# A transformer pair on one core: a split issued later, a table loaded in four pieces, whole-width sums in three more norms

## The chip, the cores and the metric

The kernel runs on one core of one Trainium2 chip. The metric is the device time of one execution in microseconds (us), as the median of several executions.

## The reference, cut to what matters

Two blocks follow each other on 256 tokens (272 with 16 meta tokens in the first) of width 1024, all in float32. The first: a gated feed-forward network (FF 2816), a token mixer with two kinds of attention, another feed-forward network. The second: a mixer made of a causal convolution with a layer norm and of a retention, cross-attention on a memory of 256 rows, a squared-ReLU network (4096), and a last norm. What the change touches is this:

```python
def rms_norm(x, g):
    ms = jnp.mean(xf * xf, axis=-1, keepdims=True)
    return xf * lax.rsqrt(ms + EPS) * g

h = h + 0.5 * swiglu(rms_norm(h, ffn1_norm), ffn1_w_in, ffn1_w_out)   # N_F1
h = h + token_mixer(rms_norm(h, mix_norm), ...)                       # N_MIX
...
mu = jnp.mean(yf, axis=-1, keepdims=True)                             # conv_module
var = jnp.mean(jnp.square(yf - mu), axis=-1, keepdims=True)
yn = (yf - mu) * lax.rsqrt(var + EPS) * ln_w + ln_b
...
scores = jnp.einsum('bnihd,bnjhd->bnhij', qc, kc) * decay_in          # retention
```

## The kernel before, in words

Activations lie transposed, features on the 128 partitions, tokens along the free axis. Every weight matrix is cut into chunks, most of them of 128 columns by 1024 (512 KB); `PHASES` lists them in their order: `f1in`, `f1out`, `mix`, `branch`, `wo`, `f2in`, `f2out`, `mixb` (20 chunks), `memk` (8), `wo2`, `xq`, `memv`, `xo`, `up`, `down`. A chunk passes four stations, one on each engine, through rings of four buffers:

- SyncE loads it into `raw` (L2076), once the low part of the chunk four before it is done (`w_lo`), or, for `memk` chunks, which are used unsplit, once TensorE has finished it (`pe_done`).
- ScalarE rounds it to `whi` (`split_hi`, L374); it waits for the load and for TensorE to have left the buffer.
- VectorE makes `wlo = raw - whi` (`split_lo`, L385).
- TensorE (PE) multiplies: three matmuls for each 128x128 tile, hi by hi, hi by lo, lo by hi (L407 to L409 in `strip`; L1719 to L1721 in `pe_phases` for `wo2` and `xo`). 24 of them, one strip, use up a chunk. `memk` has eight full float32 matmuls for each chunk (L1362).

The order on each engine is written out by hand. ScalarE and VectorE run three chunks ahead of PE (`LEAD`), and do between the splits what the stage asks for. Semaphores are waited for in program order, so an instruction that waits holds all behind it on its engine.

A **norm** needs one scale for each token: `sqsum` holds the squares summed over the eight feature tiles; the sum over the 128 partitions is PE's. Either it is taken by token (`token_sums`, L422: the tokens become the output partitions, one column for each block of 128, then ScalarE's root on 2 or 3 columns, VectorE's reciprocal, `spread` on PE, L429, which turns them back into rows on all partitions, and ScalarE's copy into `rstd`, L541), or whole (`WHOLE_SUMS`: one matmul with a matrix of ones, L460, root and reciprocal on all columns in `rstd`, L523 and L548). `pe_opening` runs the first two strips of a stage with the sums between them. The products by `rstd` come when the PSUM bank is read, so PE runs on during a norm until its banks (a ring of 3 or 4) are full.

The stage `mixb` and `memk` is one sequence of 28 steps, q = 0 to 27; step q is chunk q. ScalarE's step (`act_mixb`) begins with the split of chunk q + 3, then does its part of the retention, and from q = 8 on copies the bank of the step (`act_mixb_copy`, L1515), which waits for PE's strip. As `memk` needs no split, steps 17 to 24 have none; steps 25, 26, 27 split the chunks 0, 1, 2 of `wo2`. VectorE has the 124 taps of the convolution to do beside its splits (L1569), spread over steps 4 to 26, and the retention's products by the table `decay` (L1671) in steps 14, 16, 18 and 20. GpSimd loads that table in one DMA of 1536 KB after step 5 (L2186).

The layer norm of the convolution (`*_layer_norm`) runs over steps 26 to 31, that is into `wo2`: the sum over tiles on VectorE (L1613, L1615), the mean by a matmul of ones on PE (L1400), centring (L1619), squares on ScalarE (L1521), their sums (L1624, L1626), the sum by token on PE (called at L1403), root (L1524), reciprocal (L1629), spread (called at L1406), scaling (L1633), SiLU and high part on ScalarE (L1531, L1535), low part on VectorE (L1637). The mean stands on PE between `memk` and `wo2`; the conv tiles are needed in the fifth strip of `wo2`. The last retention tile `zt` has its high part copied on ScalarE in step 26 (L1555), its low part on VectorE (L1693) ahead of that step's taps.

Of the kernel before, what the change touches and what calls it, by code (L numbers as in the profile page):

```python
# [30 lines left out]
P = 128  # L31
# [70 lines left out]
def build(nc, io):  # L102
# [12 lines left out]
    with ctx:  # L115
# [316 lines left out]
        def blocks(width):  # L432

            return (0, P, SEG) if width == T else (0, P)
# [10 lines left out]

            return (KT - 1) * n - 4 if n else 0

        WHOLE_SUMS = (N_F2, N_XATT, N_MLP)

        def by_token(n):  # L450

# [2 lines left out]
        def pe_stat(pe, n, full):  # L454

            pe.wait_ge(sq_added, added(n + 1))
            if n:
                pe.wait_ge(norm_r, n)
            if n in WHOLE_SUMS:
                nc.tensor.matmul(STAT[:, P:P + NX], ones[:, :], sqsum[:, 0:NX], start=True, stop=True).then_inc(stat_mm, 1)  # L460
            else:
                token_sums(STAT, sqsum, blocks(T if full else NX), one_col, True, True).then_inc(stat_mm, 1)

# [8 lines left out]
        def pe_norm(pe, n, full):  # L472

            if n in WHOLE_SUMS:
                return
            pe.wait_ge(norm_inv, by_token(n))
            if n == 0:
                pe.wait_ge(ident_in, 16)
            spread(STAT[:, P:], inv, blocks(T if full else NX)).then_inc(norm_bc, 1)

        def act_prep(act, n, m, full, prep, par):
# [36 lines left out]
        def act_root(act, n, full):  # L518

            nb = len(blocks(T if full else NX))  # L520
            act.wait_ge(stat_mm, n + 1)
            if n in WHOLE_SUMS:
                nc.scalar.activation(rstd[:, 0:NX], STAT[:, P:P + NX], ACT.Sqrt, bias=epsc[:, 0:1],  # L523
                                     scale=1.0 / D).then_inc(norm_sd, 1)
                return
            nc.scalar.activation(root[:, 0:nb], STAT[:, 0:nb], ACT.Sqrt, bias=epsc[:, 0:1],
                                 scale=1.0 / D).then_inc(norm_sd, 1)
# [15 lines left out]
        def dve_inverse(dve, n, full):  # L543

            nb = len(blocks(T if full else NX))
            dve.wait_ge(norm_sd, n + 1)
            if n in WHOLE_SUMS:
                nc.vector.reciprocal(rstd[:, 0:NX], rstd[:, 0:NX]).then_inc(norm_r, 1)  # L548
                return
            nc.vector.reciprocal(inv[:, 0:nb], root[:, 0:nb]).then_inc(norm_inv, 1)  # L550

# [843 lines left out]
        def pe_layer_norm(pe, step):  # L1395
            if step == 0:

                pe.wait_ge(ln_sum, 2)
                pe.wait_ge(ra_dec, HEADS)
                nc.tensor.matmul(ps[4][:, 0:NX], ones[:, :], csq[:, 0, :], start=True, stop=True).then_inc(ln_mu, 1)  # L1400
            if step == 2:
                pe.wait_ge(ln_sum, 4)
                token_sums(ps[5], csq[:, 0, :], blocks(NX), one_col, True, True).then_inc(ln_var, 1)  # L1403
            if step == 3:
                pe.wait_ge(ln_r, 1)
                spread(ps[5][:, P:], col_inv[:, 2, :], blocks(NX)).then_inc(ln_bc, 1)  # L1406

        def pe_retention(pe, r):

# [46 lines left out]

        def act_mixb(act):
            for q in range(STEPS):
                split_hi(act, sc, 1, q, LEAD)
                if q == 0:  # L1460
                    act_norm(act, N_MIXB, False)
                if q == 1:

                    act.wait_ge(angle_step, ANGLE_STEPS)
                    nc.scalar.activation(sinv[:, :], angle[:, :], ACT.Sin).then_inc(cs_act, 1)
                    nc.scalar.activation(cosv[:, :], angle[:, :], ACT.Sin, scale=0.5).then_inc(cs_act, 1)
                if q in (ROWS0, ROWS0 + 1):
                    b = q - ROWS0
                    act.wait_ge(rows_in, 16)
                    nc.scalar.activation(vmem[:, b, :], vmem[:, b, :], ACT.Square,  # L1470
                                         accum_out=msum[:, b:b + 1]).then_inc(m_sq, 1)
                if MEM0 <= q < MEM0 + KT:
                    e = q - MEM0
                    if e == 0:
                        act.wait_ge(mem_in, 16)
                    nc.scalar.activation(mem[:, e, :], mem[:, e, :], ACT.Copy, scale=gain(N_MEM, e)).then_inc(m_scaled, 1)
                if q < 8 and q % 2 == 0:
                    act.wait_ge(acc_free, sgrp + q + 1)
                    nc.scalar.activation(sg[:, 0:NX], tg[:, 0:NX], ACT.Sigmoid).then_inc(cb_sig, 1)
                if q == 13:  # L1480
                    act.wait_ge(m_sq, 2)
                    nc.scalar.activation(col_root[:, 0, 0:2], msum[:, :], ACT.Sqrt, bias=epsc[:, 0:1],
                                         scale=1.0 / D).then_inc(m_sd, 1)
                if RV + 2 <= q < RV + 6:
                    t = q - 2 - RV
                    act.wait_ge(rv_tr, t + 1)
                    for b in range(2):
                        nc.scalar.activation(v2[:, b, t * P:(t + 1) * P], ps[3][:, NX + b * P:NX + (b + 1) * P],
                                             ACT.Copy, scale=inv[:, b:b + 1]).then_inc(rv_copied, 1)
                if q == 15:  # L1490
                    act.wait_ge(m_bc, 1)
                    nc.scalar.activation(memr[:, :], ps[7][:, 0:NX], ACT.Copy).then_inc(m_r, 1)
                if 17 <= q < 21:
                    act.wait_ge(acc_free, sgrp + q)
                    src = tg if q % 2 else tu
                    nc.scalar.activation(rg[:, q - 17, :], src[:, 0:NX], ACT.Silu).then_inc(rg_done, 1)
                if q >= RET0:
                    act_retention(act, q - RET0)
                act_layer_norm(act, q - LN0)
                if 8 <= q < RV:  # L1500
                    act_mixb_copy(act, q, qr[:, q - 8, :])
                if RV <= q < RV + 4:
                    if q == RV + 1:
                        act.wait_ge(glu_done, 4)
                    if q >= RV + 2:
                        act.wait_ge(rv_tr, q - RV - 1)
                    act_mixb_copy(act, q, (tu if q % 2 else tg)[:, 0:NX])
                if q >= 20:
                    act_mixb_copy(act, q, km[:, q - 20, :])

        def act_mixb_copy(act, q, dst):

# [4 lines left out]
        def act_layer_norm(act, step):  # L1517
            if step == 1:
                for t in (0, 2):
                    act.wait_ge(ln_cen, t // 2 + 1)  # L1520
                    nc.scalar.activation(csq[:, t:t + 2, :], cy[:, t:t + 2, :], ACT.Square).then_inc(ln_sq, 1)  # L1521
            if step == 3:
                act.wait_ge(ln_var, 1)
                nc.scalar.activation(col_root[:, 2, 0:2], ps[5][:, 0:2], ACT.Sqrt, bias=epsc[:, 0:1],  # L1524
                                     scale=1.0 / CONV).then_inc(ln_sd, 1)
                act_conv_out(act)

# [81 lines left out]
        def dve_layer_norm(dve, step):  # L1609
# [16 lines left out]
                nc.vector.tensor_tensor(csq[:, 0, :], csq[:, 0, :], csq[:, 1, :], ALU.add).then_inc(ln_sum, 1)  # L1626
            if step == 3:
                dve.wait_ge(ln_sd, 1)
                nc.vector.reciprocal(col_inv[:, 2, 0:2], col_root[:, 2, 0:2]).then_inc(ln_r, 1)  # L1629
            if step == 4:  # L1630
                dve.wait_ge(ln_bc, 1)
                for t in range(4):
                    nc.vector.scalar_tensor_tensor(cy[:, t, :], cy[:, t, :], vecs[:, V_LNW + t:V_LNW + t + 1],  # L1633
                                                   ps[5][:, P:P + NX], ALU.mult, ALU.mult).then_inc(ln_n, 1)
                for t in range(4):
                    dve.wait_ge(c_hi, t + 1)
                    nc.vector.tensor_tensor(oz2[:, 4 + t, 1, :], cy[:, t, :], oz2[:, 4 + t, 0, :],  # L1637
                                            ALU.subtract).then_inc(c_lo, 1)
# [23 lines left out]
        def dve_retention(dve, r):  # L1662
            if r % 2 == 1 and r // 2 < HEADS // 2:
                u = r // 2
                if u == 0:
                    dve.wait_ge(decay_in, 16)
                else:
                    dve.wait_ge(ry_mm, u)
                dve.wait_ge(ra_mm, u + 1)
                for half in range(2):  # L1670
# [425 lines left out]
        def _(pool):  # L2096
# [85 lines left out]
            pool.dma_start(vmem[:, :, :], io["mem_rows"]).then_inc(rows_in, 16)  # L2182
            pool.wait_ge(pe_done, sc + 3)
            pool.dma_start(mem[:, :, :], io["mem"]).then_inc(mem_in, 16)
            pool.wait_ge(pe_done, sc + 6)
            pool.dma_start(decay[:, :, :], io["decay"]).then_inc(decay_in, 16)  # L2186

        @block.scalar
        def _(act):
# [91 lines left out]
        def _(pe):  # L2281
# [3 lines left out]
            pe_ff_in(pe, "f1in", N_F1, T)  # L2285
            pe_residual(pe, "f1out", 2, T, ffn_rhs[T], lambda k: pe.wait_ge(ffs["f1"]["hlo"], k + 1))
            pe.wait_ge(const_in, 80)
            pe_mix(pe)
            pe_branch(pe)
            pe_residual(pe, "wo", 1, NX, pair_rhs(oy2, 8),  # L2290
# [137 lines left out]
```

## Time and profile before

| | |
|---|---|
| times of three executions | 987.85, 988.0, 991.9 us, median 988.0 |
| the profiled execution | 990.79 us; its span, first to last instruction, 989.0 us |
| TensorE busy | 974.1 us, 98% of the span |
| VectorE, ScalarE, GpSimd busy | 689.0, 514.0, 47.1 us |
| VectorE's busy share in the page's 40 slices, 593 to 667 us | 90% or more in each |
| mean granted clock of TensorE | 0.996 |
| traffic | 171.39 MB, 173 GB/s |

The stages that the change touches lie at these places of the span: N_F1 near 18 to 22 us, N_MIX near 208 to 225, `mixb` from 583 to 653, `memk` to 687, `wo2` from 690. In the rows, a bracket at the end gives the idle time of the engine before the instruction and what ended it. Durations of matmuls overlap; the distance of their starts is what they cost.

### The profile page before, as it was taken

How to read it: one execution, taken by the hardware profiler on the slowest of the kernel's cores; microseconds unless marked ns; L12 is line 12 of the kernel's file. 1: busy time of each engine (PE TensorE's matmuls, PEld its weight loads, DVE VectorE, ACT ScalarE, POOL GpSimd, SP SyncE). 2: the span in 40 equal slices, each digit the busy share in tenths (PEclk: the TensorE clock that was granted, in tenths of full speed). 3: DMA queues.
4: the chain of work that ended last, by engine and by line, in shares of the span. 5: the costliest groups of instructions: out<-in, count | busy, mean ns of one | idle time of the engine just before them, and what ended most of it. 6: DMA issues, size and time to landing. Idle time of an engine off the chain costs nothing.

```text
span 989.0 us, 19893 instructions
## 1 busy us (share of the span) xinstructions
PE 974.1 (98%) x7355; PEld 923.3 (93%) x7355; DVE 689.0 (70%) x1231; ACT 514.0 (52%) x829; POOL 47.1 (5%) x74
## 2 busy tenths in 40 slices
PE   8999999999999999999999999998999999999997
PEld 8999999999988898999998899987998999998886
DVE  5766665546688778867666559998785398885553
ACT  6544454455465665655454456642765365554441
POOL 4600000011220000000000000000000000000000
PEclk9999999999999999999999999999999999999998
DMA  7555565436753344555566557414545345555551
GB/s 264 192 172 182 175 229 177 155 126 174 203 160 121 106 170 172 195 188 190 183 211 213 180 171 276 150 65 159 182 150 170 129 149 200 184 190 192 177 191 58
DMA packets 46540, 171.39 MB, mean 173 GB/s; under 512 B 5770, under 2 KB 6690, under 8 KB 46032
## 3 DMA queue, kind: packets, MB, share of 16 engines
q1 hardware_dynamic: 44352, 163.20, 48.8%
q0 software_dynamic: 1984, 7.34, 2.7%
q8 instruction: 40, 0.66, 0.3%
q14 instruction: 20, 0.16, 0.1%
q10 hardware_dynamic: 144, 0.03, 0.0%
HBM read 169.47 MB, written 1.75 MB: 173 GB/s over the span
## 4 chain that ended last, share of the span: by engine, by line
PE 91%; DVE 4%; DMA 2%; ACT 2%; issue 1%; SPq 0%; DVEq 0%; ACTq 0%
PE bank L407 20%; PE bank L408 20%; PE bank L409 20%; PE bank L411 11%; PE bank L412 6%; PE bank L1362 2%; PE bank L1719 1%; PE bank L1721 1%; PE bank L1720 1%; DMA raw<-in_w_mixb 1%; DVE wlo L385 1%; PE bank L1811 1%; PE bank L1812 1%; PE bank L1813 1%; PE bank L1911 1%
## 5 line engine op out<-in xcount | busy, mean ns | idle before, releaser
L407 PE MATMUL bank<-x,whi 128*128 128x256 f32 (+1 forms) x1464 | 418.6, 286 | 2.5 <-DVE x L515 2.5
L408 PE MATMUL bank<-x,whi 128*128 128x256 f32 (+1 forms) x1464 | 415.0, 283 | 0.0
L409 PE MATMUL bank<-x,wlo 128*128 128x256 f32 (+1 forms) x1464 | 413.4, 282 | 0.0
L385 DVE TENSOR_TENSOR wlo<-raw,whi 128x1024 fp32r<-128x1024 f32 (+1 forms) x285 | 359.6, 1265 | 38.2 <-ACT whi L374 38.1
L374 ACT ACTIVATE whi<-raw 128x1024 fp32r<-128x1024 f32 (+1 forms) x285 | 309.2, 1087 | 108.7 <-PE bank L409 42.6
L407 PEld LDWEIGHTS bank<-x,whi 128*128 128x128 f32 x1464 | 275.2, 188 | 11.1 <-issue 4.1
L409 PEld LDWEIGHTS bank<-x,wlo 128*128 128x128 f32 x1464 | 275.8, 188 | 0.0
L408 PEld LDWEIGHTS bank<-x,whi 128*128 128x128 f32 x1464 | 275.0, 188 | 0.3
L411 PE MATMUL bank<-hid,whi 128*128 128x512 f32 x400 | 141.4, 396 | 0.0
L412 PE MATMUL bank<-hid,wlo 128*128 128x256 f32 x400 | 112.8, 282 | 0.0
L411 PEld LDWEIGHTS bank<-hid,whi 128*128 128x128 f32 x400 | 75.2, 188 | 18.2
L412 PEld LDWEIGHTS bank<-hid,wlo 128*128 128x128 f32 x400 | 75.1, 188 | 0.0
L495 ACT ACTIVATE x<-res,gains 128x256 fp32r<-128x256 f32 (+2 forms) x48 | 24.2, 511 | 75.7 <-DVE res L788 38.9
L662 ACT ACTIVATE hid<-hd 128x272 f32 (+3 forms) x44 | 18.7, 424 | 86.2 <-DVE hd L697 86.2
L407 PE MATMUL bank<-hid,whi 128*128 128x272 f32 (+1 forms) x208 | 59.6, 287 | 0.0
L409 PE MATMUL bank<-hid,wlo 128*128 128x272 f32 (+1 forms) x208 | 59.5, 286 | 0.0
L408 PE MATMUL bank<-hid,whi 128*128 128x272 f32 (+1 forms) x208 | 59.4, 286 | 0.0
L1569 DVE SCALAR_TENSOR_TENSOR cy<-glu,convw,cy 128x256 f32<-128x256 f32 x120 | 49.3, 476 | 0.0
L785 DVE SCALAR_TENSOR_TENSOR res<-bank,res 128x256 f32<-128x256 f32 (+1 forms) x23 | 9.7, 422 | 50.2 <-PE bank L412 50.2
L694 DVE TENSOR_TENSOR tu<-bank,rstd 128x272 f32<-128x272 f32 (+1 forms) x44 | 19.0, 431 | 36.6 <-PE bank L409 36.6
L690 DVE TENSOR_TENSOR tg<-bank,rstd 128x272 f32<-128x272 f32 (+1 forms) x44 | 19.0, 432 | 30.1 <-PE bank L409 28.9
L408 PEld LDWEIGHTS bank<-hid,whi 128*128 128x128 f32 x208 | 39.3, 189 | 0.0
(291 smaller groups left out, 1221.6 us busy)
## 6 DMA issues: line engine op xcount, KB each, us to landing
raw<-in_w_f2in SPq DMA_DIRECT2D x44, 512.0 KB, 3.4
raw<-in_w_f1in SPq DMA_DIRECT2D x42, 512.0 KB, 3.4
raw<-in_w_mix SPq DMA_DIRECT2D x35, 512.0 KB, 3.8
raw<-in_w_up SPq DMA_DIRECT2D x32, 512.0 KB, 4.3
raw<-in_w_down SPq DMA_DIRECT2D x32, 512.0 KB, 4.4
raw<-in_w_f1out SPq DMA_DIRECT2D x16, 704.0 KB, 4.0
raw<-in_w_f2out SPq DMA_DIRECT2D x16, 704.0 KB, 4.2
raw<-in_w_mixb SPq DMA_DIRECT2D x20, 512.0 KB, 3.5
```

The source lines that it names most:

```text
L374: nc.scalar.activation(whi[:, s, 0:tiles * P], raw[:, s, 0:tiles * P], ACT.Copy).then_inc(w_hi, 1)
L385: nc.vector.tensor_tensor(wlo[:, s, 0:tiles * P], raw[:, s, 0:tiles * P], whi[:, s, 0:tiles * P], ALU.subtract).then_inc(w_lo, 1)
L407: nc.tensor.matmul(out, whi[:, s, w], hi, start=first, stop=False)
L408: nc.tensor.matmul(out, whi[:, s, w], lo, start=False, stop=False)
L409: mm = nc.tensor.matmul(out, wlo[:, s, w], hi, start=False, stop=last)
L411: nc.tensor.matmul(out, whi[:, s, w], both, start=first, stop=False)
L412: mm = nc.tensor.matmul(out[:, 0:NX], wlo[:, s, w], hi, start=False, stop=last)
L495: nc.scalar.activation(x_tile(0, m, full), res_tile(m, full), ACT.Copy, scale=gain(n, m)).then_inc(x_hi, 1)
L690: nc.vector.tensor_tensor(tg[:, 0:width], out, rstd[:, 0:width], ALU.mult).then_inc(acc_free, 1)
L694: nc.vector.tensor_tensor(tu[:, 0:width], out, rstd[:, 0:width], ALU.mult).then_inc(acc_free, 1)
L1362: mm = nc.tensor.matmul(out[:, 0:NX], raw[:, s, t * P:(t + 1) * P], mem[:, t, :], start=t == 0, stop=t == KT - 1)
L1569: nc.vector.scalar_tensor_tensor(cy[:, t, :], src, w, cy[:, t, :], ALU.mult, ALU.add).then_inc(conv_step, 1)
```

## The change

It has four parts.

1. `WHOLE_SUMS` also holds N_F1 and N_MIX, whose width is T = 272; the matmul, root and reciprocal take that width. The wait for `ident`, which N_F1's spread had, moves to the head of the mixer.
2. The layer norm's variance is summed whole too: one matmul of ones over 256 columns, root and reciprocal on 256 columns in `csq`, no spread; the scaling reads `csq`.
3. From step 20 on, `split_hi` stands behind the step's copy, not at its head. It has an effect in steps 25 to 27.
4. `decay` is loaded in four DMAs of two heads (384 KB each), after steps 5, 7, 9 and 11, each also behind the landing of the one before; the product for heads 2u, 2u + 1 waits for its own piece.

```diff
-        WHOLE_SUMS = (N_F2, N_XATT, N_MLP)
+        WHOLE_SUMS = (N_F1, N_MIX, N_F2, N_XATT, N_MLP)
...
             if n in WHOLE_SUMS:
-                nc.tensor.matmul(STAT[:, P:P + NX], ones[:, :], sqsum[:, 0:NX], start=True, stop=True).then_inc(stat_mm, 1)
+                width = T if full else NX
+                nc.tensor.matmul(STAT[:, P:P + width], ones[:, :], sqsum[:, 0:width], start=True, stop=True).then_inc(stat_mm, 1)
...
             if step == 2:
                 pe.wait_ge(ln_sum, 4)
-                token_sums(ps[5], csq[:, 0, :], blocks(NX), one_col, True, True).then_inc(ln_var, 1)
-            if step == 3:
-                pe.wait_ge(ln_r, 1)
-                spread(ps[5][:, P:], col_inv[:, 2, :], blocks(NX)).then_inc(ln_bc, 1)
+                nc.tensor.matmul(ps[5][:, 0:NX], ones[:, :], csq[:, 0, :], start=True, stop=True).then_inc(ln_var, 1)
...
             for q in range(STEPS):
-                split_hi(act, sc, 1, q, LEAD)
+                if q < 20:
+                    split_hi(act, sc, 1, q, LEAD)
...
                 if q >= 20:
                     act_mixb_copy(act, q, km[:, q - 20, :])
+                    split_hi(act, sc, 1, q, LEAD)
...
-                nc.scalar.activation(col_root[:, 2, 0:2], ps[5][:, 0:2], ACT.Sqrt, bias=epsc[:, 0:1],
+                nc.scalar.activation(csq[:, 1, :], ps[5][:, 0:NX], ACT.Sqrt, bias=epsc[:, 0:1],
...
-                nc.vector.reciprocal(col_inv[:, 2, 0:2], col_root[:, 2, 0:2]).then_inc(ln_r, 1)
+                nc.vector.reciprocal(csq[:, 1, :], csq[:, 1, :]).then_inc(ln_r, 1)
...
-                if u == 0:
-                    dve.wait_ge(decay_in, 16)
-                else:
+                dve.wait_ge(decay_in, 16 * u + 16)
+                if u:
                     dve.wait_ge(ry_mm, u)
...
-            pool.wait_ge(pe_done, sc + 6)
-            pool.dma_start(decay[:, :, :], io["decay"]).then_inc(decay_in, 16)
+            for u in range(HEADS // 2):
+                pool.wait_ge(pe_done, sc + 6 + 2 * u)
+                if u:
+                    pool.wait_ge(decay_in, 16 * u)
+                pool.dma_start(decay[:, 2 * u:2 * u + 2, :], io["decay"][:, 2 * u:2 * u + 2, :]).then_inc(decay_in, 16)
```

How it moves instructions is seen at two places. The first is ScalarE at the end of `memk`, steps 25 to 27 (L374 is the split, L1515 the copy of a step's bank into `km`, L1555 the high part of the last `zt`). Before:

```order
L1555 ACTIVATE oz_108<-zt 128x256
L1515 ACTIVATE km<-bank 128x256
L374 ACTIVATE whi<-raw 128x1024
L1515 ACTIVATE km<-bank 128x256
L374 ACTIVATE whi<-raw 128x1024
L1555 ACTIVATE oz_108<-zt 128x256
L1515 ACTIVATE km<-bank 128x256
L374 ACTIVATE whi<-raw 128x1024
```

And with the change:

```order
L1555 ACTIVATE oz_108<-zt 128x256
L1515 ACTIVATE km<-bank 128x256 x2
L374 ACTIVATE whi<-raw 128x1024
L1555 ACTIVATE oz_108<-zt 128x256
L1515 ACTIVATE km<-bank 128x256
L374 ACTIVATE whi<-raw 128x1024
L1515 ACTIVATE km<-bank 128x256
L374 ACTIVATE whi<-raw 128x1024 x2
```

One split, not two, now stands ahead of the last high part L1555, and each split is behind the copy of its step.

The second is VectorE in the layer norm, from the sums of squares to the conv tiles' low parts (L385 is a split's low part). Before:

```order
L1624 TENSOR_TENSOR csq<-csq 128x512
L1626 TENSOR_TENSOR csq<-csq 128x256
L385 TENSOR_TENSOR wlo<-raw,whi 128x1024
L1629 RECIPROCAL col_inv<-col_root 128x2
L385 TENSOR_TENSOR wlo<-raw,whi 128x1024
L1633 SCALAR_TENSOR_TENSOR cy<-cy,vecs,bank 128x256 x4
L1637 TENSOR_TENSOR oz_108<-cy,oz_108 128x256 x4
```

And with the change:

```order
L1624 TENSOR_TENSOR csq<-csq 128x512
L1626 TENSOR_TENSOR csq<-csq 128x256
L385 TENSOR_TENSOR wlo<-raw,whi 128x1024
L1629 RECIPROCAL csq<-csq 128x256
L385 TENSOR_TENSOR wlo<-raw,whi 128x1024
L1633 SCALAR_TENSOR_TENSOR cy<-cy,vecs,csq 128x256 x4
L1637 TENSOR_TENSOR oz_108<-cy,oz_108 128x256 x4
```

The order is the same; the reciprocal has grown from 2 columns to 256.

## Rows read from the trace of the kernel before

**Rows 1.** The list of PE's waits: who waited for whom, us in total, times, longest.

```profile
PE bank L1400 <- DVE csq L1615: 2.7, 1, 2.7
PE bank L1379 <- ACT qr L1515: 0.8, 1, 0.8
PE bank L902 <- ACT sq L1056: 0.4, 1, 0.4
```

**Rows 2.** ScalarE's timeline, 679 to 691: start us, us, engine, line, operation, tiles.

```profile
679.00 1.06 ACT L374 ACTIVATE whi<-raw 128x1024 fp32r<-128x1024 f32 x1 [3.08 <-DMA raw<-in_w_wo]
679.97 0.37 ACT L1515 ACTIVATE km<-bank 128x256 f32<-128x256 f32 x1
683.55 1.06 ACT L374 ACTIVATE whi<-raw 128x1024 fp32r<-128x1024 f32 x1 [3.21 <-DMA raw<-in_w_wo]
684.51 0.40 ACT L1555 ACTIVATE oz<-zt 128x256 fp32r<-128x256 f32 x1
690.20 1.06 ACT L374 ACTIVATE whi<-raw 128x1024 fp32r<-128x1024 f32 x1 [2.29 <-DMA raw<-in_w_wo]
```

**Rows 3.** VectorE's timeline, 684 to 686.

```profile
684.94 0.42 DVE L1693 TENSOR_TENSOR oz<-zt,oz 128x256 fp32r<-128x256 f32 x1 [3.62 <-ACT oz L1555]
```

**Rows 4.** Busy time by stretch: each engine, granted clock, DMA share, GB/s.

```profile
690.00:694.00 4.00, 4.00 (x23) 4.00 (x22) 4.00 (x6) 2.29 (x3) 0.00 (x0) 0.57 0.68 222
```

**Rows 5.** PE's timeline, the mean matmul and the fifth strip of wo2.

```profile
689.37 0.70 PE L1400 MATMUL bank<-csq,ones 128*128 128x256 f32 x2 [2.73 <-DVE csq L1615]
...
703.42 0.28 PE L1719 MATMUL bank<-oz,whi 128*128 128x256 f32 x1
```

**Rows 6.** Timelines of ScalarE and VectorE, 692 to 703, the layer norm's steps.

```profile
692.23 1.23 ACT L1521 ACTIVATE csq<-cy 128x512 f32<-128x512 f32 x2 [0.97 <-DVE cy L1619]
...
694.56 0.43 DVE L1626 TENSOR_TENSOR csq<-csq 128x256 f32<-128x256 f32 x1
...
699.80 1.65 DVE L1633 SCALAR_TENSOR_TENSOR cy<-cy,vecs,bank 128x256 f32<-128x256 f32 x4
702.35 1.43 DVE L1637 TENSOR_TENSOR oz<-cy,oz 128x256 fp32r<-128x256 f32 x4 [0.91 <-ACT oz L1535]
```

**Rows 7.** Groups by line: count, busy us, mean ns, idle before.

```profile
L548 DVE RECIPROCAL rstd<-rstd 128x256 f32<-128x256 f32 x3 | 5.2, 1748 | 0.0
...
L523 ACT ACTIVATE rstd<-bank,epsc 128x256 f32<-128x256 f32 x3 | 1.4, 475 | 0.0
```

**Rows 8.** The chain that ended last: start us, us, what.

```profile
212.07 0.56 PE bank L422 x6
214.61 0.34 PE bank L429 x3
...
400.52 0.43 PE bank L460 x2
...
602.37 9.53 DMA raw<-in_w_mixb
```

**Rows 9.** ScalarE's timeline at the mixer's start, 217 to 225.

```profile
217.17 0.50 ACT L1044 ACTIVATE fabs<-fa,vecs 8x272 f32<-8x272 f32 x1
...
224.32 0.41 ACT L1056 ACTIVATE sq<-kn 128x272 f32<-128x272 f32 x1
```

**Rows 10.** Timelines of VectorE and PE at N_F1, 17 to 23.

```profile
17.35 2.56 DVE L385 TENSOR_TENSOR wlo<-raw,whi 128x1024 fp32r<-128x1024 f32 x2
...
21.27 0.44 DVE L690 TENSOR_TENSOR tg<-bank,rstd 128x272 f32<-128x272 f32 x1 [1.26 <-ACT rstd L541]
...
22.15 0.29 PE L407 MATMUL bank<-x,whi 128*128 128x272 f32 x1
```

**Rows 11.** Timelines of ScalarE, VectorE and PE in mixb, 611 to 621.

```profile
611.92 1.06 ACT L374 ACTIVATE whi<-raw 128x1024 fp32r<-128x1024 f32 x1 [2.97 <-DMA raw<-in_w_mixb]
...
619.55 0.41 DVE L1593 TENSOR_TENSOR hd<-bank,sinv 128x256 f32<-128x256 f32 x1
...
620.11 0.67 PE L1379 MATMUL bank<-qr,swap 128*128 128x256 f32 x2
```

More of the change, by code:

```diff
@@ L476, in pe_norm @@
             pe.wait_ge(norm_inv, by_token(n))
-            if n == 0:
-                pe.wait_ge(ident_in, 16)
             spread(STAT[:, P:], inv, blocks(T if full else NX)).then_inc(norm_bc, 1)
@@ L522, in act_root @@
             if n in WHOLE_SUMS:
-                nc.scalar.activation(rstd[:, 0:NX], STAT[:, P:P + NX], ACT.Sqrt, bias=epsc[:, 0:1],
+                width = T if full else NX
+                nc.scalar.activation(rstd[:, 0:width], STAT[:, P:P + width], ACT.Sqrt, bias=epsc[:, 0:1],
                                      scale=1.0 / D).then_inc(norm_sd, 1)
@@ L547, in dve_inverse @@
             if n in WHOLE_SUMS:
-                nc.vector.reciprocal(rstd[:, 0:NX], rstd[:, 0:NX]).then_inc(norm_r, 1)
+                width = T if full else NX
+                nc.vector.reciprocal(rstd[:, 0:width], rstd[:, 0:width]).then_inc(norm_r, 1)
                 return
@@ L1628, in dve_layer_norm @@
                 dve.wait_ge(ln_sd, 1)
-                nc.vector.reciprocal(col_inv[:, 2, 0:2], col_root[:, 2, 0:2]).then_inc(ln_r, 1)
+                nc.vector.reciprocal(csq[:, 1, :], csq[:, 1, :]).then_inc(ln_r, 1)
             if step == 4:
-                dve.wait_ge(ln_bc, 1)
+                dve.wait_ge(ln_r, 1)
                 for t in range(4):
                     nc.vector.scalar_tensor_tensor(cy[:, t, :], cy[:, t, :], vecs[:, V_LNW + t:V_LNW + t + 1],
-                                                   ps[5][:, P:P + NX], ALU.mult, ALU.mult).then_inc(ln_n, 1)
+                                                   csq[:, 1, :], ALU.mult, ALU.mult).then_inc(ln_n, 1)
                 for t in range(4):
@@ L2287, in _ @@
             pe.wait_ge(const_in, 80)
+            pe.wait_ge(ident_in, 16)
             pe_mix(pe)
```

## The prediction

> **What bounds the kernel now.** The first view is the page's first part: TensorE (PE) is busy for 974.1 of 989.0 us, so only some 15 us of idle time exist, and a change can win only there, or by taking matmuls out of PE's stream. The next view is the list of PE's waits [rows 1]. It names one large wait: the layer norm's mean matmul (L1400) stands 2.7 us for VectorE. Two others matter here: 0.8 us for ScalarE's copy of `qr`, and 0.4 us for a square of the mixer. The third view is ScalarE's timeline before that large wait [rows 2]: each weight split of wo2 (L374) waits 3 us for its load, and the copy of the last `z` tile (L1555), at 684.51, stands behind the second of these splits, which could start only at 683.55. VectorE idles 3.6 us for that copy [rows 3], then runs the last seven taps and the sums, and PE starts L1400 behind them at 689.37 [rows 5]. After that idle time the granted clock falls: its mean is 0.57 in 690 to 694 [rows 4], so most of that stretch ran at 1.2 instead of 2.4 GHz, a loss of up to (1 - 0.57) x 4 = 1.7 us. I take 1.5, since part of the stretch is small matmuls. PE reaches the fifth strip of wo2 at 703.42 [rows 5].
>
> **The late split.** From step 20 on, each split now follows the copy of its step. Step 25: the copy of `km`, at 679.97 today, is free to run at about 679.9, and the first split of wo2 (its load lands at 679.00) runs behind it, to 681.2. Step 26: the `z` copy runs at once, 0.4 us, to 681.6, instead of behind the split at 683.55 [rows 2]. VectorE does the first low part to 682.4 (1.2 us each, half of the pair in rows 10), then the work that took from 684.94 [rows 3] to 689.37, 4.4 us, to 686.8. PE came free at 689.37 - 2.73 = 686.6 [rows 5], so L1400 starts at 686.9, **2.5 us earlier**, with a wait of 0.2 in place of 2.7. So short a wait should not lower the clock: 1.5 us more. The first two strips of wo2, then at full rate, end at 687.4 + 2 x 2.86 = 693.1. (Four strips lie between 690.07 and 703.42 [rows 5]; less the 1.5 us and 0.5 us of small matmuls they take 2.86 each.)
>
> What is late next is the variance sum. ScalarE's split of the fourth wo2 chunk keeps its place, and its load lands at 690.20 [rows 2], as it is issued when PE leaves the last strip of memk, whose time does not change. It ends at 691.25, the two squares behind it take 1.23, VectorE's two adds 1.1 [rows 6], so the sum is ready at 693.6 and PE waits 0.5. Then the price of the **whole sum in the layer norm** falls due. PE gives 0.43 us for one full-width matmul (as on [rows 8] for 256 columns) and saves 0.34 of sums and some 0.15 of spreading: nothing. But the chain behind it grows: the square root, of two columns so far, is 256 wide and takes 0.48 us, and the reciprocal 1.75 [rows 7]. New chain: matmul to 694.1, ScalarE's split of the sixth chunk in front of the root to 694.5, root to 695.0, reciprocal to 696.75, VectorE's low part 1.2, so the scaling L1633 begins at 697.9. Today the first low part of the conv tile (L1637) begins 702.35 - 699.80 = 2.55 after that [rows 6] and takes 0.4: 700.9. PE would reach the fifth strip at 694.1 + 2 x 2.86 = 699.8 and waits 1.1. So it starts at 700.9 instead of 703.42: the two edits together give **-2.5 us**. Ends: -4.4 if both new waits vanish, -1.0 if they lower the clock again.
>
> A rule of the Trainium skill (VectorE: DVE Perf Modes, First, the fixed hardware budget) has the reciprocal run its divide with a repeat count of 8. Were it eight times the add of one width, 0.43 us [rows 6], it would cost 3.4 us, and the layer norm's gain would fall from 2.5 to 0.9 us; the row has four times the add, so the row's 1.75 is used.
>
> **The whole sum at N_MIX.** PE loses sums of 0.56 and spreads of 0.34 and gains one matmul, 0.43 x 272/256 = 0.46 [rows 8]: -0.44 us. The chain: the sums start at 212.07 [rows 8] and end at 212.55; root 0.49, reciprocal 1.75 x 272/256 = 1.86 to 214.95, the forget row's multiply 0.43: 215.4. ScalarE no longer carries the copy of `rstd`, so its split lies ahead of this, and `fabs` starts at 215.45 instead of 217.17 [rows 9]. With it the exp/log chain with its two table loads moves 1.7 us, and the splits and the square behind it as far as PE's own progress lets them. That square (224.32) is what PE waits for: its sum starts 0.5 to 0.6 us after PE was ready (0.4 in [rows 1]). That gap nearly goes: -0.45. Together **-0.9 us**, between -0.4 (the gap stays) and -1.3.
>
> **The whole sum at N_F1.** The same -0.44 on PE. But VectorE is in two low parts until 19.9 [rows 10], then the reciprocal takes 1.86 and the spread and copy of `rstd` go: `tg` starts at 21.75 instead of 21.27 and frees the first bank at 22.2. PE would need it for the fifth strip at 22.15 - 0.44 = 21.7 [rows 10], and waits 0.5. Net **+0.1**, between -0.4 and +0.6. The moved wait on `ident` costs nothing: that load is some 190 us old where it now stands.
>
> **The table in pieces.** The 1.5 MB of `decay` in one go held a weight load, which took 9.5 us [rows 8]: ScalarE's split at 611.92 came 3.0 us late [rows 11], and PE stood 0.8 us for the copy behind it [rows 1]. With four loads of 0.4 MB, each two steps after the last, that wait should go, and each piece is issued eight steps ahead of its use. But PE's swap matmul at 620.11 starts when VectorE's product into `hd` ends, at 619.96 [rows 11], and VectorE has next to no idle time in this stage (the busy share in the table of the profile). PE arrives 0.9 us earlier and waits there. So this part gives **0**, between -0.9 (it is kept) and +0.5 (a piece holds a load).
>
> Sum: -2.5 - 0.9 + 0.1 + 0 = -3.3 us. The profiled execution took 990.79 us (span 989.0 and 1.8 around it) and would take 987.5. The median of the three runs is 988.0, 2.8 below the profiled one; I apply the same difference: **984.7 us**. The median run may lack the slow-clock stretch; then 1.5 us of the gain is not there to be had, which is in the range. Within 0.5% (4.9 us) this measurement cannot tell from no change, so the forecast is no change.
>
> **The rivals.**
> (1) *All is kept.* PE keeps the 0.9 us of the table, and the new waits of the layer norm are short, as loads come a little sooner: 3.3 + 0.9 + 1.6 = 5.8 less, 982.2 us. For it: the loads' landing times vary. Against it: rows 11 show VectorE as the bound, and the reciprocal's 1.6 us stands in the chain whatever the loads do.
> (2) *The new waits bite.* The 0.5 and 1.1 us of idle time, close together, lower the clock again, or the median has no slow stretch to lose: the gain is 1.8, 986.2 us. Against the first: PE stood 0.8 and 0.4 us elsewhere [rows 1], and the mean granted clock over the whole span is 0.996. A milder form is that the late split does nothing, since the `z` copy stands behind the first split anyway: were that load late by 2.3 us too, only the 0.9 of N_MIX would be left, 987.1.
> (3) *The pieces hold the weights.* Each piece puts the load beside it behind, as the whole table did. One such delay cost ScalarE 3.0 us [rows 11]; VectorE has no slack there. If the three further pieces each cost 3.0 that reach VectorE: +9.0 - 3.3 = +5.7, 993.7 us, slower. It decides only if a load needs more than the three steps, some 9 us, that it is issued ahead of its split; today it took 9.5 beside four times the bytes [rows 8]. The Trainium skill (DMA: Bandwidth & Descriptors, Measured) advises batches of at least 1 MiB, which speaks against the pieces.
>
> **How the numbers follow.** Forecast 0.52; rival 1 0.24; rival 2 with its milder form 0.21; rival 3 0.03. Only rival 1 is below the bound of 983.1, only rival 3 above 992.9: faster 0.24, same 0.73, slower 0.03. The range reaches from rival 1, 982.2, to just past rival 2's milder form, 987.4.
>
> **What would show it.** Right: L1400's wait under 0.5 us, with L1555's last copy ahead of the split; no stretch at half clock near 690; new PE waits of about 0.5 before the variance matmul (L1404 of the changed kernel) and about 1.1 before the fifth strip of wo2; a PE wait of 0.5 near 22; no wait for `w_mixb` near 610, but PE waiting for VectorE near 620. Wrong: no wait at the fifth strip (the reciprocal was hidden), PE early after 620, or a late `w_mixb` load beside a piece.

## The result, and the profile after

The changed kernel takes 986.76 us in the median of 14 executions (985.63 to 989.41), the kernel before, timed with it, 991.41 (987.85 to 993.55): a ratio of 0.9961, with a 95% interval of 0.9951 to 0.9971, that is 3.9 us faster (2.9 to 4.9). The 988.0 on which the prediction's absolute number stood was the low end of what the kernel before does: its median was 990.5 to 991.4 in every later set of 14 to 34 executions.

The profiled execution took 985.63 us:

```profile
span 983.8 us, 19860 instructions
PE 970.6 (99%) x7337; PEld 920.2 (94%) x7337; DVE 694.1 (71%) x1231; ACT 514.0 (52%) x827; POOL 48.0 (5%) x77
```

PE's list of waits, us in total, times, longest:

```profile
PE bank L407 <- DVE x L514: 2.2, 4, 1.0
...
PE bank L1380 <- DVE hd L1593: 1.0, 1, 1.0
PE bank L1718 <- DVE oz L1637: 0.8, 1, 0.8
...
PE bank L1404 <- DVE csq L1626: 0.6, 1, 0.6
```

L1401 (L1400 before) is gone from the list, where it led with 2.7 us [rows 1]; the square of the mixer too. (The waits for `x`, L407, are in stages that the change leaves alone; they sum to 2.5 us in the profile before.) In place of the two stand the variance matmul (L1404), the fifth strip of wo2 (L1718) and, for the swap matmul (L1380), VectorE instead of ScalarE. ScalarE's timeline from step 25 on, which answers to [rows 2]:

```profile
678.03 0.38 ACT L1515 ACTIVATE km<-bank 128x256 f32<-128x256 f32 x1 [3.85 <-PE bank L1363]
678.31 1.05 ACT L374 ACTIVATE whi<-raw 128x1024 fp32r<-128x1024 f32 x1
679.26 0.41 ACT L1555 ACTIVATE oz<-zt 128x256 fp32r<-128x256 f32 x1
681.48 0.38 ACT L1515 ACTIVATE km<-bank 128x256 f32<-128x256 f32 x1 [1.82 <-PE bank L1363]
681.76 1.05 ACT L374 ACTIVATE whi<-raw 128x1024 fp32r<-128x1024 f32 x1
...
688.46 1.06 ACT L374 ACTIVATE whi<-raw 128x1024 fp32r<-128x1024 f32 x1 [2.19 <-DMA raw<-in_w_wo]
...
691.69 1.06 ACT L374 ACTIVATE whi<-raw 128x1024 fp32r<-128x1024 f32 x1 [0.18 <-DMA raw<-in_w_wo]
692.66 0.46 ACT L1524 ACTIVATE csq<-bank,epsc 128x256 f32<-128x256 f32 x1
```

The order is now copy, split, `z` copy, copy, split: L1555 starts at 679.26 instead of 684.51. The splits behind the copies find their loads landed; the next one, at 688.46, still ends 2.2 us of waiting. VectorE's timeline, answering to [rows 3, 6]:

```profile
680.53 0.42 DVE L1692 TENSOR_TENSOR oz<-zt,oz 128x256 fp32r<-128x256 f32 x1
...
691.41 0.42 DVE L1626 TENSOR_TENSOR csq<-csq 128x256 f32<-128x256 f32 x1
691.76 1.22 DVE L385 TENSOR_TENSOR wlo<-raw,whi 128x1024 fp32r<-128x1024 f32 x1
693.14 1.75 DVE L1629 RECIPROCAL csq<-csq 128x256 f32<-128x256 f32 x1 [0.17 <-ACT csq L1524]
694.81 1.17 DVE L385 TENSOR_TENSOR wlo<-raw,whi 128x1024 fp32r<-128x1024 f32 x1
695.89 1.66 DVE L1633 SCALAR_TENSOR_TENSOR cy<-cy,vecs,csq 128x256 f32<-128x256 f32 x4
698.45 1.43 DVE L1637 TENSOR_TENSOR oz<-cy,oz 128x256 fp32r<-128x256 f32 x4 [0.90 <-ACT oz L1535]
```

The `z` low part starts at 680.53 instead of 684.94. Behind the sums (691.41) stand a low part, the 1.75 us reciprocal, one more low part, then the scaling L1633 at 695.89 and, 2.56 us later, the conv tiles' low parts. PE's timeline, answering to [rows 5]:

```profile
684.96 0.70 PE L1401 MATMUL bank<-csq,ones 128*128 128x256 f32 x2
...
691.89 0.70 PE L1404 MATMUL bank<-csq,ones 128*128 128x256 f32 x2 [0.58 <-DVE csq L1626]
...
699.02 0.36 PE L1718 MATMUL bank<-oz,whi 128*128 128x256 f32 x1 [0.78 <-DVE oz L1637]
```

Its new waits are 0.58 and 0.78 us. The granted clock in the same places, answering to [rows 4] (the last three columns are clock, DMA share, GB/s):

```profile
684.00:688.00 4.00, 3.94 (x29) 3.44 (x28) 3.70 (x5) 1.33 (x2) 0.00 (x0) 1.00 0.54 186
688.00:692.00 4.00, 3.42 (x30) 3.21 (x29) 3.13 (x6) 3.36 (x5) 0.00 (x0) 1.00 0.91 355
692.00:696.00 4.00, 4.00 (x33) 3.95 (x34) 3.83 (x4) 2.40 (x3) 0.00 (x0) 1.00 0.71 255
```

It stays at 1.00. At the mixer's start, ScalarE's rows that answer to [rows 9]:

```profile
214.95 0.52 ACT L1045 ACTIVATE fabs<-fa,vecs 8x272 f32<-8x272 f32 x1 [0.48 <-DVE fa L1187]
...
222.12 0.41 ACT L1057 ACTIVATE sq<-kn 128x272 f32<-128x272 f32 x1
```

`fabs` starts 2.2 us sooner, and the square too, at 222.12 instead of 224.32. At N_F1, VectorE and PE, answering to [rows 10]:

```profile
19.46 1.84 DVE L549 RECIPROCAL rstd<-rstd 128x272 f32<-128x272 f32 x1
21.34 0.44 DVE L691 TENSOR_TENSOR tg<-bank,rstd 128x272 f32<-128x272 f32 x1
```

```profile
21.83 0.39 PE L407 MATMUL bank<-x,whi 128*128 128x272 f32 x1
```

The reciprocal takes 1.84 us, `tg` is where it was, and PE's fifth strip starts 0.3 us sooner. In `mixb`, VectorE and PE, answering to [rows 11]:

```profile
617.82 0.41 DVE L1593 TENSOR_TENSOR hd<-bank,sinv 128x256 f32<-128x256 f32 x1
```

```profile
618.37 0.67 PE L1380 MATMUL bank<-qr,swap 128*128 128x256 f32 x2 [1.04 <-DVE hd L1593]
```

PE's swap matmul starts as VectorE's product ends, as before, only now after a wait of 1.04 us.

How far ahead of before the changed kernel's profile is at each place, from these rows:

| place | before | after | ahead |
|---|---|---|---|
| fifth strip of `f1in` | 22.15 | 21.83 | 0.3 |
| square of the mixer | 224.32 | 222.12 | 2.2 (PE: 1.7, since it waited for it) |
| third swap matmul of `mixb` | 620.11 | 618.37 | 1.7 |
| mean matmul of the layer norm | 689.37 | 684.96 | 4.4 |
| fifth strip of wo2 | 703.42 | 699.02 | 4.4 |
| end of the span | 989.0 | 983.8 | 5.2 |

The last 0.8 us come in the stage `down`, whose code is the same, and are hardly the change's: of the two further profiles of the changed kernel below, one has this faster `down` and one has not. The stretch of 60 us in it holds 345 matmuls (the first count in brackets, PE's) instead of 341; first the row of before, then that of after:

```profile
900.00:960.00 60.00, 60.00 (x341) 52.25 (x340) 30.93 (x37) 24.96 (x33) 0.00 (x0) 1.00 0.57 184
```

```profile
900.00:960.00 60.00, 60.00 (x345) 52.55 (x345) 32.14 (x38) 26.41 (x32) 0.00 (x0) 1.00 0.58 192
```

### The profile page after: what moved, and what is told of

It is laid out like the page before. It is cut to its first block, busy times and chain, and to the rows that moved or that the text cites. A ratio compares the mean times of both kernels' runs of the same rounds, so it can differ in the third digit from the quotient of the medians.

```text
span 983.8 us, 19860 instructions
## 1 busy us (share of the span) xinstructions
PE 970.6 (99%) x7337; PEld 920.2 (94%) x7337; DVE 694.1 (71%) x1231; ACT 514.0 (52%) x827; POOL 48.0 (5%) x77
## 3 DMA queue, kind: packets, MB, share of 16 engines
HBM read 169.47 MB, written 1.75 MB: 174 GB/s over the span
## 4 chain that ended last, share of the span: by engine, by line
PE 89%; DVE 7%; ACT 2%; DMA 1%; issue 1%; SPq 0%; DVEq 0%
PE bank L407 20%; PE bank L408 20%; PE bank L409 20%; PE bank L411 11%; PE bank L412 6%; PE bank L1363 2%; DVE wlo L385 2%; DVE cy L1569 1%; PE bank L1810 1%; PE bank L1811 1%; PE bank L1812 1%; PE bank L1910 1%; PE bank L1885 1%; PE bank L965 1%; ACT whi L374 1%
## 5 line engine op out<-in xcount | busy, mean ns | idle before, releaser
L407 PE MATMUL bank<-x,whi 128*128 128x256 f32 (+1 forms) x1464 | 418.5, 286 | 2.4 <-DVE x L514 2.2
L385 DVE TENSOR_TENSOR wlo<-raw,whi 128x1024 fp32r<-128x1024 f32 (+1 forms) x285 | 359.5, 1265 | 38.7 <-ACT whi L374 38.7
L374 ACT ACTIVATE whi<-raw 128x1024 fp32r<-128x1024 f32 (+1 forms) x285 | 308.9, 1087 | 95.5 <-PE bank L409 43.0
L407 PEld LDWEIGHTS bank<-x,whi 128*128 128x128 f32 x1464 | 275.2, 188 | 11.0 <-issue 3.6
L407 PE MATMUL bank<-hid,whi 128*128 128x272 f32 (+1 forms) x208 | 59.6, 287 | 0.0
L691 DVE TENSOR_TENSOR tg<-bank,rstd 128x272 f32<-128x272 f32 (+1 forms) x44 | 19.0, 432 | 28.7 <-PE bank L409 28.7
```

Of the source, the lines that this page charges most:

```text
L374: nc.scalar.activation(whi[:, s, 0:tiles * P], raw[:, s, 0:tiles * P], ACT.Copy).then_inc(w_hi, 1)
L385: nc.vector.tensor_tensor(wlo[:, s, 0:tiles * P], raw[:, s, 0:tiles * P], whi[:, s, 0:tiles * P], ALU.subtract).then_inc(w_lo, 1)
L407: nc.tensor.matmul(out, whi[:, s, w], hi, start=first, stop=False)
L691: nc.vector.tensor_tensor(tg[:, 0:width], out, rstd[:, 0:width], ALU.mult).then_inc(acc_free, 1)
```

## The experiments

Each kernel is compared with the kernel before on the same chip. "Faster by" is worked out from the ratio and 990.5 us.

**Each part alone.** Late split alone:

```diff
@@ kernel before
             for q in range(STEPS):
-                split_hi(act, sc, 1, q, LEAD)
+                if q < 20:
+                    split_hi(act, sc, 1, q, LEAD)
...
                 if q >= 20:
                     act_mixb_copy(act, q, km[:, q - 20, :])
+                    split_hi(act, sc, 1, q, LEAD)
```

> The kernel before with the late split alone. My theory: the split held the last z copy (L1555), so the wait of L1400 falls from 2.7 to about 0.2 us, PE's clock does not fall at 690, PE waits 0.6 us for the variance sums, and the short chain by token leaves no wait at the fifth strip of wo2: 3.5 us faster (2.1 if the clock has no part in it). Rival: the late split only moves the wait, and the gain of the whole change comes from the norms: under 1 us.

Measured: 0.9979 (0.9968 to 0.9991), 2.1 us faster. Its waits of PE:

```profile
PE bank L1379 <- DVE hd L1595: 1.1, 1, 1.1
PE bank L422 <- DVE csq L1628: 0.7, 1, 0.7
```

The wait of L1400 has left the list, the one for the variance sums is 0.7 us, and there is none at the fifth strip. The rival falls. But the size is 2.1, not 3.5; a likely reason, not shown, is that the low clock does not follow that wait in every execution (below). A second set, beside the last experiment:

> The kernel before with the late split alone, again: 2.1 us faster than before, as measured (0.9 to 3.2), with a wide spread of its times under the theory of the late table.

Measured: 0.998 (0.9968 to 0.9992). As expected.

The table in pieces alone (the diff's last two parts):

> The kernel before with the table in pieces alone. My theory: the wait at 612 goes (0.8 us) and comes back at the third swap matmul at 620, where PE waits for VectorE: 0.0 us, within 0.3. Rival: the gain is kept, 0.9 us faster.

Measured: 1.0006 (0.9994 to 1.0017): no gain. PE's swap matmul waits 1.1 us for VectorE, as in the changed kernel. The same wait, 1.1 us for `hd`, stands above in the list of `only_late`, which has the whole table. This profile also shows the layer norm's wait of 2.7 us without a low clock behind it; its PE row, and the stretch behind:

```profile
690.22 0.48 PE L1400 MATMUL bank<-csq,ones 128*128 128x256 f32 x1 [2.71 <-DVE csq L1615]
```

```profile
692.00:697.00 5.00, 5.00 (x45) 5.00 (x45) 4.93 (x7) 2.81 (x5) 0.00 (x0) 1.00 0.80 245
```

Whole sums at N_F1 and N_MIX alone (`WHOLE_SUMS` and the widths):

> The kernel before with whole sums at N_F1 and N_MIX alone. My theory now: 1.2 us at N_MIX (0.4 of PE's stream and 0.6 to 0.8 of the wait at 224) and 0.3 at N_F1, 1.5 us faster; as predicted it was 0.8. Rival: the long reciprocal eats it at N_F1, and only 0.8 is left.

Measured: 0.998 (0.9969 to 0.9991), 2.0 us faster. Then each of them:

> The kernel before with the whole sum at N_MIX alone. My theory: 1.2 us up to 230 us of the span, so 1.2 us faster, and 0.2 to 0.4 more if the wait of L1400 shrinks as in only_norms. Rival: the gap at 224 only moves, 0.4 us.

Measured: 0.9991 (0.9978 to 1.0004), 0.9 us faster, not clear of nothing by its interval.

> The kernel before with the whole sum at N_F1 alone. My theory: PE saves 0.44 us of small matmuls and waits 0.3 to 0.5 us for the bank behind the reciprocal: 0.0 us, within 0.3. Rival: the saving is kept, 0.4 faster.

Measured: 0.999 (0.9977 to 1.0003), 1.0 us faster, likewise unclear. In its profile PE waits 0.3 us for `tg` (L691) and the stage is level with before. The two do not tell 0.0 from 0.4 us.

The whole variance sum alone (the diff's layer norm parts):

> The kernel before with the whole variance sum in the layer norm alone. My theory: the reciprocal of 1.75 us lengthens the chain to the conv tiles by 1.6 us, PE waits about 1.0 us at the fifth strip of wo2, L1400's wait of 2.7 and the low clock stay: 0.9 us slower. Rival: it is hidden or saves PE's spread, 0.1 to 0.3 us faster.

Measured: 1.0014 (0.9999 to 1.0028), 1.4 us slower by the ratio, though the interval still touches no change. PE's waits:

```profile
PE bank L1400 <- DVE csq L1612: 2.6, 1, 2.6
PE bank L1716 <- DVE oz L1634: 1.3, 1, 1.3
```

L1716 is the fifth strip of wo2: 1.3 us of waiting for the conv tiles, where before there was none. The layer norm's whole sum puts a wait there, as the theory said.

**One part taken out of the changed kernel.** The late split out:

> The changed kernel with the split at the head of the step again. My theory: L1400's wait of 2.3 to 2.7 us is back, and in some executions the low clock behind it, 1.6 us: 2 to 3.5 us slower than the changed kernel, 0.5 to 2 faster than before. Rival: the other parts carry the gain, and it is within 0.5 us of the changed kernel.

Measured: 0.9993 (0.9978 to 1.0007). Without it the other three parts are worth 0.7 us, so by this measure the late split carries 3.2 of the 3.9, where alone it gave 2.1; the intervals, over 1 us to each side, do not tell these two apart. The wait is back:

```profile
PE bank L1401 <- DVE csq L1613: 2.4, 1, 2.4
```

The profiled execution shows the low clock behind the layer norm's wait: the last three numbers of its row of the windows are the granted clock (0.57), the share of DMA and GB/s.

```profile
688.00:692.00 4.00, 4.00 (x23) 4.00 (x22) 4.00 (x6) 2.28 (x3) 0.00 (x0) 0.57 0.93 309
```

The layer norm's whole sum out:

> The changed kernel with the layer norm's variance by token again; the other three parts stay. My theory: the whole sum costs the 0.9 us that PE waits at the fifth strip of wo2, so this is 0.6 to 0.9 us faster than the changed kernel: about 4.6 us faster than before. Rival: the whole sum saves PE time in company, and this is the changed kernel or slower.

Measured: 0.9948 (0.9932 to 0.9964), 5.2 us faster than before, 1.3 more than the 3.9 of the changed kernel, which comes from another set; the two intervals overlap. PE's waits:

```profile
PE bank L1380 <- DVE hd L1596: 1.1, 1, 1.1
PE bank L422 <- DVE csq L1629: 0.8, 1, 0.8
```

The one at the fifth strip is gone, that for the variance sums stays.

The table in one load again:

> The changed kernel with the table in one load again. My theory: PE waits 0.9 us at 611 and correspondingly less at 617, where it waits for VectorE in any case: the changed kernel's time within 0.3 us. Rival: in company the table is worth its 0.9 us, and this is 0.9 slower than the changed kernel.

Measured: 0.9973 (0.996 to 0.9987), median 988.91, with its twelve times in two heaps, five from 985.36 to 987.12 and seven from 988.88 to 991.11. Beside it the changed kernel:

> The changed kernel itself, beside the next three on one chip. My theory: 3.9 us faster than before, as measured (2.9 to 4.9), with PE waits of 0.6 at L1404 and 0.9 at the fifth strip of wo2 again, and no low clock near 690.

Measured: 0.9959 (0.9945 to 0.9973), median 987.06, waits of 0.5 and 0.8 us. So the table in pieces was perhaps worth something here, though the intervals overlap. Both again:

> The changed kernel, as the pair of all_but_table_2. Theory now: pieces never hold a split by more than 2.3 us, and PE's wait near 617 is VectorE's; 3.9 us faster than before, with a narrow spread of its times.

Measured: 0.9966 (0.9953 to 0.9979), median 987.20.

> The changed kernel with the whole table, again. Theory now: where the table lands within 10 us of its issue the time is the changed kernel's, where it takes 12 or more PE waits 2 to 3 us near 612 and its clock falls, 3 to 4 us more; the median is 1 to 2 us above changed_3 and the spread wider. Rival, as predicted: within 0.3 us of changed_3, and the first pair was noise.

Measured: 0.997 (0.9957 to 0.9982), median 987.13: no difference. And the same pair on the kernel before with the late split: `only_late_2` above has the whole table, `late_table` adds the pieces.

> The kernel before with the late split and the table in pieces. Theory now: 1 to 2 us faster than only_late_2 in the median, 3 to 4 faster than before. Rival: within 0.3 us of only_late_2.

Measured: 0.996 (0.9949 to 0.9971), median 987.29, beside 0.998 and a median of 989.34 without the pieces. Over all executions the changed kernel has a mean of 987.05 (33) and the same with one load 988.01 (24); the late split with pieces 987.36 (12), without 988.52 (23). Taken pair by pair, each pair on one chip, the pieces are 1.3, 0.5 and 1.6 us faster in the mean, with standard errors of 0.6, 0.5 and 0.5. Most of it lies in the longer executions: with each kernel's executions put together, the means of the shorter halves differ by 0.2 us (986.3 and 986.6) and 0.7 us (986.5 and 987.3), those of the longer halves by 1.7 (987.8 and 989.5) and 1.6 (988.2 and 989.8).

Whether the landing of the table makes those executions long is another question. In the nine profiles with one load it landed 7.7 to 12.2 us after its issue, and PE's wait at the swap matmuls follows it: where it took 7.7 to 9.2 us (`only_late`, `only_norms`, `only_ln`) PE waits 1.0 to 1.1 us for VectorE, exactly as with pieces; where it took 10.0 to 10.3 us (five profiles) PE waits 0.6 to 0.9 us for ScalarE's `qr`; only in `only_mix`, at 12.2 us, is the wait long. ScalarE, PE and the stretch behind in that profile:

```profile
613.69 1.06 ACT L374 ACTIVATE whi<-raw 128x1024 fp32r<-128x1024 f32 x1 [4.95 <-DMA raw<-in_w_mixb]
```

```profile
615.07 1.22 PE L1382 MATMUL bank<-qr,swap 128*128 128x256 f32 x2 [2.75 <-ACT qr L1518]
```

```profile
616.00:621.00 5.00, 5.00 (x25) 4.91 (x23) 4.38 (x10) 1.58 (x3) 0.00 (x0) 0.50 0.51 189
```

The split waits 4.95 us for its weights instead of 2.97 [rows 11], PE 2.75, and then its granted clock is 0.50, that is 1.2 GHz, for the whole next stretch; the span was 992.8 us. The profile before issued its table at nearly the same time (601.5 us, here 601.3) and ended 3.8 us sooner.

That is one profile, of a kernel outside the sets compared. The one profile inside them of a long execution with one load, `only_late_2` (990.36 us), is long for another reason. PE's waits for `x` in it, then in `only_late` (986.93 us), and the granted clock of the first behind its wait of 2.1 us:

```profile
PE bank L407 <- DVE x L515: 3.0, 4, 2.1
```

```profile
PE bank L407 <- DVE x L515: 1.2, 4, 0.5
```

```profile
12.00:15.50 3.50, 3.41 (x15) 3.41 (x16) 2.29 (x5) 3.50 (x5) 3.50 (x7) 0.51 0.76 250
```

The spans differ by 3.5 us (988.6 and 985.1). The tables are issued at 604.3 and 600.9 us, so 3.4 of the 3.5 are lost before the table is asked for. The pieces can't help there. So a gain of some 1 us from the pieces in these sets is likely, and its cause is not shown.

**A version faster than before, and perhaps than the changed kernel.** Two orders were tried for the two new waits. The first puts the scaling ahead of VectorE's low part of that step:

```diff
@@ changed kernel, dve_layer_norm
-            if step == 4:
+            if step == 3:
                 dve.wait_ge(ln_r, 1)
                 for t in range(4):
                     nc.vector.scalar_tensor_tensor(cy[:, t, :], ...).then_inc(ln_n, 1)
+            if step == 4:
                 for t in range(4):
                     dve.wait_ge(c_hi, t + 1)
```

> The changed kernel with the scaling by the reciprocal ahead of VectorE's low part of the sixth wo2 chunk, not behind it. My theory: the conv tiles come 1.1 us sooner, the wait of 0.9 us at the fifth strip goes, 0.9 us faster than the changed kernel, 4.8 faster than before. Rival: ScalarE's table load or PE's other waits take its place, no gain.

Measured: 0.9951 (0.9933 to 0.9969), 4.9 us faster than before. PE has no wait at the fifth strip; the one for the variance sums is 0.8 us. The second adds to it:

```diff
@@ act_layer_norm, behind the root
-                act_conv_out(act)
@@ act_wo2
-                split_hi(act, oc, 1, j, LEAD)
                 act_layer_norm(act, STEPS + j - LN0)
+                split_hi(act, oc, 1, j, LEAD)
+                if j == 2:
+                    act_conv_out(act)
@@ dve_wo2
-                dve_layer_norm(dve, STEPS + j - LN0)
+                if j != 1:
+                    dve_layer_norm(dve, STEPS + j - LN0)
+                if j == 0:
+                    dve_layer_norm(dve, STEPS + 1 - LN0)
                 split_lo(dve, oc, 1, j, LEAD)
```

> As scale_first, and the layer norm's squares and root stand ahead of ScalarE's split of their step, its second sums ahead of VectorE's low part. My theory: both new waits go, 0.6 before the variance matmul and 0.9 at the fifth strip: 1.5 us faster than the changed kernel, 5.4 faster than before. Rival: the splits, now later, hold strips 4 to 6 of wo2, and PE waits there as long.

Measured: 0.9942 (0.9926 to 0.9958), 5.7 us faster than before, median 985.39 (984.72 to 986.15). PE's waits:

```profile
PE bank L1380 <- DVE hd L1592: 1.1, 1, 1.1
...
PE bank L1718 <- DVE oz L1637: 0.4, 1, 0.4
```

The variance matmul no longer waits; the fifth strip still does, 0.4 us. The intervals of `all_but_ln`, `scale_first` and `eager` overlap each other's and the changed kernel's, so none is shown to be faster than it; all their medians (985.39 to 985.95) are below each of its three (986.76 to 987.20).

## Why the prediction was right or wrong

The predicted direction and mechanism held, its reading of the number did not. It gave -3.3 us and called that no change: "Within 0.5% (4.9 us) this measurement cannot tell from no change". **That step failed**: 14 executions tell 0.39% from nothing, with an interval of 0.1% to each side. A change worked out at 3.3 us, with every case but one of those weighed on the faster side, should have been told as a gain. A second step failed below it: the sum was made of terms that were mis-sized in opposite senses. By the place in the profile, the changed kernel is 4.4 us ahead at the fifth strip of wo2 where 3.3 was foreseen, and most of the difference is the term of the two norms: -0.9 + 0.1 = -0.8 foreseen, 1.7 in that profile, 2.0 in the time of `only_norms` (0.9 to 3.1). Its mis-sized part is PE's wait for the square of the mixer, below. Against this, the layer norm's part (late split and whole sum, -2.5) counted a low clock that is not always there; with the table it is worth some 3.9 - 2.0 = 1.9 us in time. That -3.3 came near the measured -3.9 is in part luck. The absolute number failed as well: "I apply the same difference" to a median of three took 988.0 for the typical time, and the kernel before is at 990.5 to 991.4. The time itself lies in the range, near its upper end, for that reason.

By its terms:

- *Late split*: right to 0.2 us where the profile tells. L1555 moved by 5.2 us (to 679.26; it was foreseen at 681.2, and everything in the changed kernel runs some 1.7 us ahead by then, which makes 681.0 of the measured place), the mean matmul by 2.7 beyond the other parts, and the wait for the variance sums is 0.58 for 0.5. The clock's part was counted as if it were always there. Near 690 it fell in the profiles of before, `only_norms`, `all_but_late`, `only_mix` and `only_f1`, all with a wait of 2.3 to 2.7 us, and did not in those of `only_table` and `only_ln`, with 2.7 and 2.6. In none of the eleven profiles without that wait did it fall there. In each of the five, (1 - clock) x length over the 8 us behind the wait gives 1.6 to 1.7 us. Probably only a share of the foreseen 1.5 us is in the median; how often the clock falls is not known, but alone the late split gave 2.1.
- *Whole sum in the layer norm*: 1.1 us of waiting at the fifth strip foreseen, 0.78 measured in the changed kernel, 1.3 alone. The end of this term's range was mis-added: with both new waits gone, 2.5 + 0.5 + 1.1 makes -4.1, not -4.4. The four strips, by the figures given, take 2.84 us each and not 2.86, which changes nothing. In time, leaving it out of the changed kernel gave 1.3 us, and `only_ln` alone cost 1.4; neither is clear of nothing by its interval, and both point the same way.
- *N_MIX*: -0.9 foreseen, and a lead of 1.2 gained over the stage in the profiles of the changed kernel (1.4 from the fifth strip of `f1in` to the square, in the table above), of `only_norms` and of `only_mix` (0.5 ahead at the sums and 1.7 behind the squares in the changed kernel). The mis-sized term is the wait for the square: "-0.45", where 0.6 to 0.8 went. The chain up to `fabs` was right: 214.95, and with PE's 0.5 us of lead at the sums that is the foreseen 215.45. But the square was held to PE's progress, so that only the 0.45 us of the gap would go. It moved by the 1.7 us of `fabs`, net of that lead, and was done before PE needed it.
- *N_F1*: +0.1 foreseen, the profile shows PE 0.3 ahead there, of which 0.1 is the start. `tg` came at 21.34, not 21.75: the low parts before it ended 0.4 us sooner, and the reciprocal began at 19.46 instead of the foreseen 19.9 [rows 10]. In two further profiles with this sum, `only_f1` and `only_norms`, PE waits 0.3 us for `tg` and is level with before once the different start is taken off, so the foreseen +0.1 stands as well as -0.2 does; the time of `only_f1` cannot tell them apart.
- *Table in pieces*: 0 foreseen, by the wait for VectorE at 620. That mechanism is what the profiles show: 1.0 to 1.1 us of waiting for L1593 in each kernel with pieces, and `only_table` has no gain. But the term was read from one execution, with a landing of 10.2 us. At 12.2 us (`only_mix`) the one load cost PE 2 us more of waiting and the clock, a case that the term and its range leave out. The mean over the sets with the late split, about 1 us in favour of the pieces, lies at the range's end of -0.9; that it comes from such landings is not shown. Rival 1 asked for PE to be early after 620 and did not come: PE waited for VectorE there. Rival 3, pieces that hold the weights, did not come either: the longest hold in a profile with pieces was 2.3 us (`changed_again`) and reached nobody. Of rival 2, the new waits did not lower the clock: 0.58 and 0.78 us, and 1.00 behind both.

The Trainium skill (VectorE: DVE Perf Modes, First, the fixed hardware budget) gives the reciprocal's divide a repeat count of 8. Taken as eight times an add this was weighed against the row's 1.75 us; on 272 columns the reciprocal took 1.84 us, so the row held. The Trainium skill (DMA: Bandwidth & Descriptors, Measured) advises batches of at least 1 MiB, which would have kept the table whole. Here the pieces of 384 KB were slower in no set by more than its interval (`only_table` 1.0006, 0.9994 to 1.0017), and 0.5 to 1.6 us faster in the mean in the three pairs with the late split.

What stays open: how often the whole table lands as late as in `only_mix`, as one profile of nine shows it; what makes the longer executions with one load long; how often the clock falls behind the wait of 2.7 us; and why `only_table` measured nothing. Part of the reason for the last may be that PE's 2.7 us of waiting at the layer norm takes up what is gained ahead of it; this was not tried by itself.

## What to carry to other kernels

Look at what a late load holds up, not only at what needs the load: one split behind a DMA held a 0.4 us copy, and through it VectorE, PE and the clock; moving three instructions gave 2.1 us alone, and taking the move out of the changed kernel cost 3.2 of its 3.9. A form that shortens one chain (a whole-width sum) can lengthen another: price the wider reciprocal where its result is needed soon (here 7 us after the sums), and put its reader ahead of work that can wait. And take a transfer's landing from several executions: here it was 7.7 to 12.2 us for the same load, and what PE waited for changed with it. Before a long execution is put down to one cause, look at where in the span it fell behind.

## What the hardware did that was not expected

- The same 2.3 to 2.7 us of idle time lowered PE's clock to 1.2 GHz in five profiles and left it at 2.4 in two, of 2.6 and 2.7 us. Where it fell, the mean over the next 8 us was 0.79 or 0.80, a loss of 1.6 to 1.7 us. In `only_late_2` a wait of 2.1 us near the start of the span (L407 for `x`, near 10 us) was followed by a mean granted clock of 0.51 from 12 to 15.5 us; waits of 1.6 to 1.9 us at that place in `late_table`, `scale_first` and `only_mix` were followed by 1.00.
- PE's rate in an unchanged stage differs between executions at a granted clock of 1.00: 345 matmuls in 60 us of `down` in two profiles of the changed kernel, 341 or 342 in its third and in all of the other kernels, worth 0.8 us over the stage. What sets it was not found.
- The load of 1536 KB landed 7.7 to 12.2 us after its issue in nine profiles, beside weight loads issued by the same code.
